# State-space tables of a hybrid decoder layer: angles by split-row products, the swapped table by DMA, three chunks in the first pass, WT on VectorE alone

## The edit

The exponents (times 8) and the reduced angles are laid out on 80 partitions and each split into three bf16 parts (high, middle, low). A product of these rows with a small matrix of integers (ecst) gives the exponents or angles of one slot of 8 groups on all 128 partitions, in PSUM; 18 such products make eight slots of Eh and one of E8. The rows no longer go through DRAM. The matmuls that exchanged the halves of WT, and ScalarE's evictions of them, are replaced by eight DMA transfers from WT to WB. The first pass takes three chunks, so the loads of tiles 0 and 1 are interleaved with the four quarters of weights, and chunk 2 goes to banks 4 and 5. VectorE makes all 16 pieces of WT; GpSimd made four of them. The sums of squares of tiles 1, 7, 8, 10, 11 and 12 come from 32 matmuls on the squares without a tree; before, those of 6, 7 and 8 did (tile 0 has none in either). The columns of a tile are stored slice by slice. The diff, cut to its core:

```diff
-        NWT = 12
-        DIRECT = (6, 7, 8)
+        NWT = 16
+        EM = [(v, i) for b in range(3) for v in "LT" for i in range(3 * b, 3 * b + 3)]
+        DIRECT = (1, 7, 8, 10, 11, 12)
+        KC = 3
+        def tile_count(n):
+            return 16 * (n // 4 + (n % 4 > 1))
...
-            e.wait_ge(s_gV, 2)
-            for r_ in range(2):
-                e.dma_start(out=rowt_d[r_], in_=hg[:, 4 + r_, :]).then_inc(s_row, 16)
-            e.wait_ge(s_row, 32)
-            def rows(i, set_, j):
-                for r_, sem in ((0, s_lrow[j]), (1, s_trow[j])):
-                    e.dma_start(out=set_[r_], in_=rowt_d[r_:r_ + 1, 8 * i:8 * i + 8, :].rearrange("o g q -> o (g q)").partition_broadcast(128).rearrange("p o f -> p (o f)")).then_inc(sem, 16)
-            e.wait_ge(s_w[3], 32)
-            for i in range(8):
-                if i >= 3:
-                    e.wait_ge(s_Eh, i - 2)
-                rows(i, esets[i % 3], i % 3)
+            for q in range(4):
+                if q < NWT // 4:
+                    e.wait_ge(s_WT, 4 * q + 4)
+                else:
+                    e.wait_ge(s_pc, 2 * (16 - NWT))
+                for h in range(2):
+                    e.dma_start(out=WB[64 * h:64 * h + 64, 16 * q:16 * q + 16], in_=WT[64 - 64 * h:128 - 64 * h, 16 * q:16 * q + 16]).then_inc(s_WB, 16)
+            e.wait_ge(s_E8, 1)
...
-            for r_, sem in ((0, s_lrow[0]), (1, s_trow[0])):
-                for b in range(8):
-                    e.dma_start(out=eset[r_][16 * b:16 * b + 16, :], in_=rowt_d[r_:r_ + 1, 8 * b:8 * b + 8, :].rearrange("o g q -> o (g q)").partition_broadcast(16).rearrange("p o f -> p (o f)")).then_inc(sem, 16)
...
-            e.dma_start(out=cstb[:], in_=cstb_d[:, :]).then_inc(s_cstb, 16)
-            by_k = lambda ap: ap.rearrange("p (c k f) -> p c k f", c=2, k=16)
             for j in range(4):
-                e.dma_start(out=by_k(xr[0])[:, :, 4 * j:4 * j + 4, :], in_=by_k(xp_d[0])[:, :, 4 * j:4 * j + 4, :]).then_inc(s_w[j], 16)
+                if j == 0:
+                    e.dma_start(out=A(168, 1152)[0:80], in_=ecst_d[:, :]).then_inc(s_ecst, 16)
+                for n in range(2):
+                    e.dma_start(out=xr[n][:, 1024 * j:1024 * j + 1024], in_=xp_d[n, :, 1024 * j:1024 * j + 1024]).then_inc(s_x01[j], 16)
                 e.dma_start(out=Wssm[:, 4 * j:4 * j + 4, :], in_=wh_d[:, 4096 * j:4096 * j + 4096].rearrange("p (k c) -> p k c", k=4)).then_inc(s_w[j], 16)
+                if j == 0:
+                    e.dma_start(out=cstb[:], in_=cstb_d[:, :]).then_inc(s_cstb, 16)
...
-            for n in range(1, 4):
+            for n in range(2, 4):
...
-            def wbp(i):
-                if 2 * i + 2 <= NWT:
-                    e.wait_ge(s_WT, 2 * i + 2)
-                else:
-                    e.wait_ge(s_pc, 2 * (2 * i + 2 - NWT))
-                if i:
-                    e.wait_ge(s_WB, i)
-                for h in range(2):
-                    o = e.matmul(bank[4 + h], lhsT=permb, rhs=WT[:, 8 * i + 4 * h:8 * i + 4 * h + 4].rearrange("p g c h -> p (g c h)"), start=True, stop=True)
-                o.then_inc(s_wp, 1)
+            def eprod(m):
+                v, i = EM[m]
+                if m == 0:
+                    e.wait_ge(s_ecst, 16)
+                    e.wait_ge(s_rows, 2)
+                elif m == 3:
+                    e.wait_ge(s_rows, 4)
+                if m >= 2:
+                    v_, i_ = EM[m - 2]
+                    e.wait_ge(s_ex if v_ == "L" else s_e1, i_ + 1)
+                e.matmul(bank[4 + m % 2], lhsT=ecst[:, i, :], rhs=(RL if v == "L" else RT)[0:80], start=True, stop=True).then_inc(s_em, 1)
+            EMID = {5: (10,), 8: (14, 15), 9: (16,)}
+            EEND = {3: (6, 7), 4: (8, 9), 5: (11,), 6: (12, 13), 9: (17,)}
+            for m in range(6):
+                eprod(m)
             e.wait_ge(s_cstb, 16)
             for k in range(64):
                 n, cc = divmod(k, 2)
                 if cc == 0 and k < 56:
-                    if n:
-                        e.wait_ge(s_xr[n % 4], 16 * (n // 4 + (n % 4 > 0)))
+                    if n > 1:
+                        e.wait_ge(s_xr[n % 4], tile_count(n))
                 if k == 56:
                     e.wait_ge(s_xr[0], 112)
-                    e.wait_ge(s_xr[1], 128)
...
-                if k >= 2:
+                if k > KC:
                     e.wait_ge(s_zt, k - 1)
+                elif k == KC:
+                    e.wait_ge(s_zt, 2)
                 v0, v1 = vplan(k)
                 if k == 0:
+                    def slices(kks, chunks):
+                        for kk in kks:
+                            for c2 in chunks:
+                                for h in range(2):
+                                    i = e.matmul(bank[first_bank(c2) + h], lhsT=xr[c2 // 2][:, 256 * kk + 128 * (c2 % 2):256 * kk + 128 * (c2 % 2) + 128],
+                                                 rhs=Wssm[:, kk, 512 * h:512 * h + 512], start=(kk == 0), stop=(kk == 15))
+                                if kk == 15:
+                                    i.then_inc(s_z, 1)
                     for j in range(4):
-                        e.wait_ge(s_wsd, 4 * j + 4)
-                        for c2 in range(2):
-                            for h in range(2):
-                                for kk in range(4 * j, 4 * j + 4):
-                                    i = e.matmul(bank[2 * c2 + h], lhsT=xr[0][:, 2048 * c2 + 128 * kk:2048 * c2 + 128 * kk + 128],
-                                                 rhs=Wssm[:, kk, 512 * h:512 * h + 512], start=(kk == 0), stop=(kk == 15))
-                            if j == 3:
-                                i.then_inc(s_z, 1)
-                        if j == 2:
+                        e.wait_ge(s_x01[j], 32)
+                        if j == 3:
                             ssum(0)
-                if k < 2:
+                            ssum(1)
+                        if j == 1:
+                            e.wait_ge(s_e1, 3)
+                            slices(range(4), (2,))
+                        for kk in range(4 * j, 4 * j + 4):
+                            e.wait_ge(s_wsd, kk + 1)
+                            slices((kk,), (0, 1) if j == 0 else (0, 1, 2))
+                if k < KC:
                     continue
                 for h in range(2):
                     if k < 56:
                         for kk in range(16):
-                            i = e.matmul(bank[2 * (k % 2) + h], lhsT=xr[n % 4][:, 2048 * cc + 128 * kk:2048 * cc + 128 * kk + 128],
+                            i = e.matmul(bank[2 * (k % 2) + h], lhsT=xr[n % 4][:, 256 * kk + 128 * cc:256 * kk + 128 * cc + 128],
                                          rhs=Wssm[:, kk, 512 * h:512 * h + 512], start=(kk == 0), stop=(kk == 15))
...
-                        if 5 <= k < 9:
-                            wbp(2 * k - 10)
+                        for m in EMID.get(k, ()):
+                            eprod(m)
...
-                if cc == 0 and n < 4:
+                if cc == 0 and 2 <= n < 4:
                     ssum(n)
-                if 5 <= k < 9:
-                    wbp(2 * k - 9)
+                for m in EEND.get(k, ()):
+                    if m == 6:
+                        e.wait_ge(s_zt, 3)
+                    eprod(m)
...
+            def eexp(i):
+                m = EM.index(("L", i))
+                e.wait_ge(s_em, m + 1)
+                if i < 3:
+                    e.wait_ge(s_rows, 4)
+                else:
+                    e.wait_ge(s_Eh, i - 2)
+                e.activation(out=esets[i % 3][0], in_=bank[4 + m % 2], func=AF.Exp).then_inc(s_ex, 1)
+            def trig(i):
+                a_, si_, co_ = esets[i % 3]
+                e.wait_ge(s_e1, i + 1)
+                e.activation(out=si_, in_=co_, func=AF.Sin, scale=TURN)
+                e.activation(out=co_, in_=co_, func=AF.Sin, scale=0.5 * TURN).then_inc(s_a, 1)
+                e.wait_ge(s_a, i + 1)
+                e.activation(out=co_, in_=co_, func=AF.Square, scale=SQ2).then_inc(s_eA, 1)
...
+            for v, (full, mid, R_) in enumerate(((lG, midL, RL), (tG, midT, RT))):
+                e.wait_ge(s_gV, v + 1)
+                e.activation(out=R_[32:48], in_=mid[32:48], func=AF.Copy).then_inc(s_rows, 1)
+                e.activation(out=R_[64:80], in_=full[64:80], func=AF.Copy).then_inc(s_rows, 1)
...
+            for i in range(3):
+                eexp(i)
             e.wait_ge(s_cols, 16)
-            wscale(0)
-            wscale(1)
-            wscale(2)
-            square(0)
-            wscale(3)
+            for j in range(4):
+                e.wait_ge(s_x01[j], 32)
+                for n in range(2):
+                    i_ = e.activation(out=sqr[n][:, 1024 * j:1024 * j + 1024], in_=xr[n][:, 1024 * j:1024 * j + 1024], func=AF.Square)
+                    if j == 3:
+                        i_.then_inc(s_sq, 1)
+                wscale(j)
```

(171 more changed lines are left out.)

102 lines of the change are left out of this document (36 added, 66 removed).

## The program it belongs to

```python
def s5_mixer(u, a_re, a_im, b_re, b_im, c_re, c_im, d, log_dt, glu_w, glu_b):
    ...
    lam = lax.complex(a_re.astype(jnp.float32), a_im.astype(jnp.float32))
    dt = jnp.exp(log_dt.astype(jnp.float32))[:, None]
    a_bar = jnp.exp(lam * dt)
    b_mat = lax.complex(b_re.astype(jnp.float32), b_im.astype(jnp.float32))
    b_bar = ((a_bar - 1.0) / lam)[..., None] * b_mat
    bu = jnp.einsum('bsgh,gph->bsgp', uf.astype(jnp.complex64), b_bar)
    a_seq = jnp.broadcast_to(a_bar, bu.shape)
    _, states = lax.associative_scan(_scan_combine, (a_seq, bu), axis=1)
    ...
    y = jnp.einsum('bsgp,ghp->bsgh', states, c_mat).real + d.astype(jnp.float32) * uf
...
        h = rmsnorm(x, norm_mix_g[l])
        z = h @ w_in[l]
        z_ssm = z[..., :SSM_WIDTH]
        z_sgu = z[..., SSM_WIDTH:]
        ...
        x = x + mixed @ w_out[l]
        h = rmsnorm(x, norm_mlp_g[l])
        x = x + jnp.square(jax.nn.relu(h @ w_up[l])) @ w_down[l]
    return rmsnorm(x, norm_final_g)
```

## Where the time went without the edit

| what | before |
|---|---|
| time, median of 3 runs | 1703.49 us (1699.85 to 1740.33) |
| time of the profiled execution | 1700.92 us |
| span of the profiled (slowest) core | 1699.4 us |
| TensorE matmul busy | 1589.1 us (94%) |
| VectorE busy | 1219.3 us (72%) |
| ScalarE busy | 628.8 us (37%) |
| GpSimd busy | 364.0 us (21%) |
| chain of waits, by engine | PE 78%, DVE 7%, DMA 6%, POOL 3%, issue 3%, ACT 2%, SPq 1% |
| bytes moved by DMA | 171.92 MB, mean 101 GB/s |

### Profiler output for the unedited kernel

One profiled execution on the slowest core, in us unless ns is written; L12 is line 12 of the kernel. 1 busy time (PEld: TensorE's weight loads), 2 busy tenths in 40 slices (PEclk: granted clock), 3 DMA queues, 4 the chain that ended last, 5 costly groups with the idle time before them and its releaser, 6 DMA issues.

```text
span 1699.4 us, 27251 instructions; the slowest of 8 cores (1683.6 to 1699.4 us)
## 1 busy us (share of the span) xinstructions
PE 1589.1 (94%) x8368; PEld 762.6 (45%) x8368; DVE 1219.3 (72%) x3513; ACT 628.8 (37%) x829; POOL 364.0 (21%) x507
## 2 busy tenths in 40 slices
PE   2788989999998999799999999999999999999995
PEld 0344434555455556444444444444444444444432
DVE  6457779889766458545479987777876777777877
ACT  3766555455451224244354420144002420044212
POOL 5000007666300024745500000000000000000100
PEclk9899999999999999999999999999999999999998
DMA  9855334555672535376635555555555555555835
GB/s 159 150 99 98 53 69 93 112 124 128 124 126 51 118 88 125 59 117 198 106 56 86 89 85 89 87 88 88 87 87 87 88 87 87 87 88 87 134 65 198
DMA packets 48636, 171.92 MB, mean 101 GB/s; under 512 B 6320, under 2 KB 8816, under 8 KB 43376
## 3 DMA queue, kind: packets, MB, share of 16 engines
q0 software_dynamic: 30000, 125.78, 45.3%
q1 hardware_dynamic: 18496, 44.39, 8.5%
HBM read 278.32 MB, written 17.60 MB: 174 GB/s over the span
## 4 chain that ended last, share of the span: by engine, by line
PE 78%; DVE 7%; DMA 6%; POOL 3%; issue 3%; ACT 2%; SPq 1%; DVEq 0%; POOLq 0%; ACTq 0%
PE PA L1042 21%; PE PB L1042 20%; PE PA L724 18%; PE PA L925 4%; PE PA L766 3%; PE PA L730 3%; DMA arena<-w_hist 3%; DMA arena<-rowt 2%; PE PA L899 1%; PE PB L652 1%; DMA arena<-slabs 1%; POOL arena L549 1%; POOL arena L551 1%; DVE arena L1578 1%; DVE arena L1417 1%
## 5 line engine op out<-in xcount | busy, mean ns | idle before, releaser
L1042 PE MATMUL PA<-arena 128*128 128x512 bf16 x1792 | 394.4, 379 | 3.9 <-DMA arena<-slabs 2.3
L724 PE MATMUL PA<-arena 128*128 128x512 bf16 x1728 | 393.9, 382 | 0.5 <-ACT arena L1163 0.5
L1042 PE MATMUL PB<-arena 128*128 128x512 bf16 x1664 | 365.3, 379 | 2.2 <-DVE arena L1834 1.5
L1042 PEld LDWEIGHTS PA<-arena 128*128 128x128 bf16 x1792 | 175.1, 98 | 216.5 <-issue 7.2
L1578 DVE SCALAR_TENSOR_TENSOR arena<-PB,arena 128x128 bf16<-128x128 f32 x896 | 195.6, 285 | 87.6 <-PE PB L652 87.2
L1042 PEld LDWEIGHTS PB<-arena 128*128 128x128 bf16 x1664 | 162.7, 98 | 199.0 <-issue 3.2
L724 PEld LDWEIGHTS PA<-arena 128*128 128x128 bf16 x1728 | 165.5, 98 | 185.8 <-issue 6.6
L1954 DVE TENSOR_TENSOR arena<-arena,PA 128x512 f32<-128x512 f32 x184 | 119.2, 683 | 33.2 <-PE PA L1042 27.6
L1542 DVE TENSOR_TENSOR arena<-arena 128x2048 bf16<-128x2048 bf16 (+1 forms) x96 | 105.9, 1104 | 30.3 <-ACT arena L1148 22.7
L766 PE MATMUL PA<-arena 128*128 128x512 bf16 x512 | 117.4, 383 | 4.1 <-DVE arena L1600 4.1
L1148 ACT ACTIVATE arena<-arena 128x4096 bf16<-128x4096 bf16 x32 | 115.5, 3609 | 5.2 <-DMA arena<-w_hist 4.8
(11 more groups left out here) (258 smaller groups left out, 1971.9 us busy)
## 6 DMA issues: line engine op xcount, KB each, us to landing
arena<-slabs POOLq DMA_DIRECT2D x146, 512.0 KB, 5.2
arena<-xp POOLq DMA_DIRECT2D x31, 1024.0 KB, 10.8
arena<-w_uv POOLq DMA_DIRECT2D x4, 2048.0 KB, 17.1
arena<-xT SPq DMA_DIRECT2D x16, 512.0 KB, 14.5
yT<-arena SPq DMA_DIRECT2D x32, 256.0 KB, 2.8
tab<-arena SPq DMA_DIRECT2D x8, 768.0 KB, 11.6
arena<-tab SPq DMA_DIRECT2D x8, 768.0 KB, 5.6
arena<-w_hist POOLq DMA_DIRECT2D x4, 1024.0 KB, 31.4
```

What stands on the lines that cost most here:

```text
L724: i = e.matmul(bank[2 * (k % 2) + h], lhsT=xr[n % 4][:, 2048 * cc + 128 * kk:2048 * cc + 128 * kk + 128], rhs=Wssm[:, kk, 512 * h:512 * h ...
L1042: o = e.matmul(bank_of(u, m), lhsT=w_[:, i, :], rhs=X[:, i, :], start=(first and i == 0), stop=(i == 7), skip_group_check=not first)
```

## Forecast, written ahead of the run

The change was taken to act in the first 250 us, where TensorE waits for the weight load, then VectorE and table moves. 4 + 5 + 6 - 2 = 13 us off 1703.5 gave about 1690, range 1679 to 1703.

## On the chip

The kernel now needs 1.4% less time.

The changed kernel took 1677.42 us (median of 4; 1676.99 to 1680.56) against 1704.2 us before: ratio 0.9855, 95% interval 0.9831 to 0.9879. The profiled execution took 1676.99 us (before 1700.92).

A forecast was written before the change was run, and what follows sets the result against it.

The forecast's parts named there:

- The load: Weight load at the start: two tile slices per quarter take 10.9 us, so the last quarter lands near 59 instead of 51.
- Three chunks by 67.4: First pass: earlier squaring and 24 products starting near 60 sum three chunks by about 67.4, giving back 4 us.
- VectorE done with WT near 74, before tree 2 is needed: After the first pass: VectorE's four more table pieces, 2.2 us each, end near 74, before tile 2's tree is needed.
- The swap: Chunks after 67.4: eviction waits (2.6 us), a tree wait and sixteen swap products, now DMA, save some 5 us more.
- Later, 6 us of VectorE's waits: Later block products: of 7.8 us block-read waits and 6.3 us idle in 200 to 250, about 6 saved.
- Three more direct sums, 1.8 us: Sums of squares on TensorE: three more direct sums cost 1.8 us, at 0.78 against 0.19 us each.

## Review

### Why the prediction was right in its direction and too small

The main cause of the gain: in the kernel before, TensorE stood twice in the middle of the block products because VectorE, which reads their results, was held by the tables of angles and powers, by waiting for them or by working on them. Those two pauses, 3.3 and 5.7 us, and the slower products behind them, 2.6 and 1.8 us, are 13.4 of the 22.1 us that the change had gained by the first own chunk.

The second of the two is shown by a run. It belongs to the table E8: VectorE stood 5.5 us for rows from DRAM and TensorE 5.7 us for VectorE, and without those reads alone chunks 20 to 23 took 31.5 instead of 37.6 us, nearly all of the 6.6 us that the change gains there. The first is shown in part. It lies in chunks 10 to 14, which took 48.2 us before and 40.9 after, and its rows are these (kernel before, VectorE's, then TensorE's):

```profile
166.84 0.69 DVE L1417 TENSOR_TENSOR arena<-arena 128x512 bf16<-128x512 f32 x1 [1.82 <-ACT arena L1122]
...
168.92 0.58 PE L652 MATMUL PB<-arena 128*128 128x128 bf16 x4 [3.29 <-DVE arena L1522]
...
170.21 6.21 PE L724 MATMUL PA<-arena 128*128 128x512 bf16 x16
```

VectorE waited 1.8 us for ScalarE's sine and cosine and then worked 3.5 us on the last two slots of Eh (slots are parts of 8 groups), with the block reads behind them in its order. With these slots placed one chunk earlier, all else as before, the pause shrank to 1.96 us, the sixteen products behind it took 3.61 us, and chunks 10 to 14 took 44.5 us. Without any rows read from DRAM, and the slots at their old place, the pause stayed (3.1 us) and those chunks took 47.6 us: here the rows were not the cause.

By stretches the change gained 3.9 us before chunk 6, 3.3 in chunks 6 to 9, 7.3 in 10 to 14, none in 15 to 19, 6.6 in 20 to 23 and 1.0 after, 22.1 in all.

Step by step:

- **The load.** It was said that a second tile in front of the last quarter of weights would delay it from 51 to 59 us. It landed at 52.1 on the slowest core, and over the eight cores at 52.6 in the median against 50.2 before, 2.3 us later and not 8. The trace shows why: up to 52 us GpSimd's queue had moved as much in both kernels, but before, 1.6 MB of that was data behind the weights in the queue (weights 4.2, tile 0 1.0 and constants 0.1 MB come to 5.3). The DMA view of the queues from 0 to 52 us, of the kernel before and then of the changed one (packets, MB, share of the 16 engines):

```profile
q0 software_dynamic: 2015, 6.93, 86.1%
```

```profile
q0 software_dynamic: 2013, 6.95, 84.4%
```

  The transfer of tile 1 landed at 56.6 us before (issued at 7.2, 49.4 us to landing), only 5.6 us behind the last weights. The Trainium skill, "DMA: Bandwidth & Descriptors", section "Why a DMA increments its semaphore by 16 and not by 1", says that the up to 16 engines of a transfer finish independently of each other; the 1.6 MB agree with that, as the engines ahead of the slowest had gone on to the next tile.
- **Three chunks by 67.4.** They were summed by 63.2, so chunk 3 started 5.8 us sooner and not 4. But 1.9 us were given back by chunk 6, so this part came to 3.9 us, near the 4 forecast, by another way: the third chunk itself is worth little, as, with two chunks in the first pass of the changed kernel, chunk 6 started at the same 92.0 us and the own chunks 1.3 us later. What counts before chunk 6 is that the squares no longer stand between the last weights and their scaling, together with the rows being gone: with the squares moved and the rows of Eh still read chunk 6 came 7.7 us later than before, with the rows away alone 0.8 us sooner (within what profiles differ by), with both 3.3 us sooner. Each of the two hid the other.
- **VectorE done with WT near 74, before tree 2 is needed.** It was done at 78.3 and TensorE waited 2.3 us for the tree. With four of the pieces back on GpSimd the tree started no sooner (79.4 against 79.2 us in the median of the cores) and the own chunks 0.6 us later, so that part of the change is neutral. Most of VectorE's instructions with two SBUF inputs took 1.59 us beside GpSimd's and 0.69 us without. The Trainium skill, "GPSIMD Engine Reference", section "Specifications", says that GpSimd's interfaces to SBUF are shared with VectorE and contended by VectorE instructions with two SBUF inputs. The trace agrees: the sum with one input in PSUM kept 0.69 us.
- **The swap.** Its waits and its sixteen products, with a wait for a tree, were put at some 5 us. Chunks 6 to 9 gained 3.3. That is the price read from the traces of this stretch: twelve of the swap's products of 0.22 us and one wait of 1.8 us are gone, six table products have come, 3.1 us. With the rows away, the squares moved and the swap left on TensorE chunk 6 started at 92.6 us, near the changed kernel's 92.0, and chunks 6 to 9 took 33.3 us instead of 29.0. No run put the swap alone back, so its own share stays argued.
- **Later, 6 us of VectorE's waits.** This is the step that failed: the sum had 6 us less 1.8 for direct sums, 4.2 in all, and 14.9 us came (7.3 + 6.6 + 1.0). It took the 7.8 us of waits for block reads and the idle time of one window for the whole price. It left out the pause of 3.3 us in chunk 14, which the same view of waits listed under another line of VectorE, and it left out what each pause costs behind itself. The line left out is, from the view of TensorE's waits in the kernel before:

```profile
PE PB L652 <- DVE arena L1522: 3.3, 1, 3.3
```

  After the pause of 3.3 us sixteen products took 6.2 us, after the one of 5.7 us 5.5 us, where 3.6 us is the rule. Those two, 2.6 and 1.8 us, are 4.4 us in no wait at all; with the pause of 3.3 us they are 7.7 of the 10.7 us by which this step was too small. The granted clock tells it: 0.83 in 160 to 180 and in 240 to 260 us before, so in part at the lower level of 1.2 GHz, and 1.00 in both stretches after. The Trainium skill, "TensorE: Matmul & The Clock Gate", section "HAM oscillation — how this bites in real kernels", says that an array left waiting is throttled again and starts its next group at the half rate. The trace agrees for these two pauses; after one of 1.99 us in the changed kernel the products kept their pace.
- **Three more direct sums, 1.8 us.** No stretch shows them as a loss: chunks 20 to 23, which hold tiles 10 and 11, took 31.0 us with direct sums and 31.5 with trees (kernel before without E8's rows). On TensorE a direct sum did take 0.94 instead of 0.19 us; in exchange the short waits of that stretch (0.6 and 0.2 us for VectorE, 0.6 for ScalarE on one core of the run with trees) were gone. No run changed the direct sums alone, so what the dropped trees gave is not shown.

What stays open is the inside of the 7.3 us in chunks 10 to 14. By the traces it is 3.3 us of waits (5.3 before, 2.0 after), 2.9 us more for work at the lower clock and 0.8 us of one direct sum less in this stretch. Placed one chunk earlier in the kernel before, the last two slots gave 3.7 us, most of it the products that were no longer slow; placed two chunks earlier, in the kernel without rows and with the squares moved, nothing; put late in the changed kernel they cost 1.9. The rest may lie with the slots before them, which the changed kernel also finishes ahead of the block products, or with the trees; neither was taken apart. Put together in the kernel before, no rows, the squares moved and the last slots earlier gave 7.7 us by the first own chunk, as two new waits arose from it; so 14.4 of the 22.1 us are in no combination that was rebuilt there.

The forecast came out too small because the sum priced the later pauses by a part of their waits alone.

### What to carry to other kernels

Price a pause of TensorE by the wait and by the slower products behind it, and look for both under every line that ends a wait, not under the largest one. When an engine executes in order, ask for each transfer it waits on which unrelated work stands behind that wait: the block reads do not use E8, yet the wait for its rows stopped them. And test two suspected waits together as well as alone: up to chunk 6, moving the squares alone made things 7.7 us worse and dropping the rows alone gave 0.8 us, while both gave 3.3 us.

### What was not expected of the hardware

- By 52 us the same 6.9 MB had been moved in both kernels, and adding 1.2 MB (tile 1 and the small matrix of integers) ahead of the last weights delayed them by 2.3 us (52.6 against 50.2, medians over the cores): before, 1.6 MB that lay behind them in the queue had moved by then.
- Pauses of nearly the same length differ in what follows. In the changed kernel TensorE waited 1.99 us in chunk 12 and the next products kept their pace; with the last slots late it waited 2.15 us in chunk 14 and the next sixteen took 5.30 us. Nor does the price grow with the pause: in the kernel before and its variants sixteen products took 3.61 us after a pause of 1.96 us, 5.30 after 2.81 and 3.11 us, 6.21 after 3.29 us and 5.46 after 5.74 us. The row of the first, from the changed kernel's timeline, is

```profile
144.85 0.38 PE L654 MATMUL PB<-arena 128*128 128x128 bf16 x4 [1.99 <-DVE arena L1613]
145.07 3.62 PE L743 MATMUL PA<-arena 128*128 128x512 bf16 x15
```
